# Mixer: the next tile's nt scores in banks 3 and 4, a later wait for their mask, and two gate products in the next tile

**Trace summary.** The page is one execution under the profiler, slowest core; times in us unless marked ns, Lnnn a source line. Parts: engine busy times, 40 slices in busy tenths (PEclk is TensorE's granted clock), DMA queues, the critical chain, the costliest instruction groups (busy, mean ns, idle before and its releaser), DMA issues. The chain is left out here.

```text
span 3428.9 us, 73171 instructions
## 1 busy us (share of the span) xinstructions
PE 3117.6 (91%) x31104; PEld 2718.9 (79%) x31104; DVE 1643.0 (48%) x2519; ACT 932.5 (27%) x1782; POOL 319.0 (9%) x325
## 2 busy tenths in 40 slices
PE   5999999999999998959888888888867999969998
PEld 5999899999999997537777777777734888758886
DVE  7576554466344443235656565656413322244443
ACT  3476544342122220002322222223212111121111
POOL 5000000000000001011313131313100000000000
PEclk9999999999999999979999999999976999989999
DMA  4011322232443226342333333332441333241221
GB/s 116 26 50 42 104 89 79 86 114 72 67 89 94 71 91 228 127 127 78 86 91 86 90 81 96 86 90 61 115 157 45 123 114 111 92 166 56 73 73 43
DMA packets 397504, 316.00 MB, mean 92 GB/s; under 512 B 91040, under 2 KB 365728, under 8 KB 396224
## 3 DMA queue, kind: packets, MB, share of 16 engines
q1 hardware_dynamic: 374960, 303.38, 29.9%
q0 software_dynamic: 2304, 8.39, 0.6%
q10 hardware_dynamic: 19984, 0.35, 0.3%
HBM read 191.97 MB, written 120.09 MB: 91 GB/s over the span
## 5 line engine op out<-in xcount | busy, mean ns | idle before, releaser
L1116 PE MATMUL in_ps<-in_hT_high,in_w_high 128*128 128x420 f32 x2080 | 753.4, 362 | 7.5 <-POOL in_hT_low L501 7.5
L1116 PE MATMUL in_ps<-in_hT_high,in_w_low 128*128 128x420 f32 x2080 | 736.7, 354 | 0.0
L1116 PE MATMUL in_ps<-in_hT_low,in_w_high 128*128 128x420 f32 x2080 | 736.6, 354 | 0.0
L1116 PEld LDWEIGHTS in_ps<-in_hT_high,in_w_high 128*128 128x128 f32 x2080 | 393.3, 189 | 32.9 <-issue 22.1
L1116 PEld LDWEIGHTS in_ps<-in_hT_low,in_w_high 128*128 128x128 f32 x2080 | 392.8, 189 | 13.1 <-issue 6.4
L1116 PEld LDWEIGHTS in_ps<-in_hT_high,in_w_low 128*128 128x128 f32 x2080 | 393.0, 189 | 7.4
L2991 PE MATMUL mixo_ps<-mixo_w_high,mixo_y_high 128*128 128x512 f32 x512 | 160.8, 395 | 17.4 <-DVE mixo_w_low L2967 17.4
L2991 PE MATMUL mixo_ps<-mixo_w_low,mixo_y_high 128*128 128x512 f32 x512 | 162.1, 397 | 0.0
L2991 PE MATMUL mixo_ps<-mixo_w_high,mixo_y_low 128*128 128x512 f32 x512 | 160.8, 395 | 0.0
L1764 ACT ACTIVATE mixp_tu_inv<-mixp_ps 128x512 f32<-128x512 f32 (+1 forms) x170 | 94.4, 555 | 232.3 <-PE mixp_ps L1865 231.0
L2205 DVE TENSOR_TENSOR mixp_qi<-mixp_ps,mixc_eye 128x256 f32<-128x256 f32 x170 | 69.6, 421 | 177.2 <-PE mixp_ps L1865 174.7
(11 more groups left out here) (470 smaller groups left out, 5855.6 us busy)
## 6 DMA issues: line engine op xcount, KB each, us to landing
pc<-in_outs SPq DMA_DIRECT2D x270, 208.0 KB, 2.0
in_w_tile<-in_w_in_dram SPq DMA_DIRECT2D x52, 512.0 KB, 4.0
mixp_rw_in<-pc SPq DMA_DIRECT2D x16, 1024.0 KB, 5.4
mixo_y_in<-yt SPq DMA_DIRECT2D x16, 1024.0 KB, 6.2
mixp_gate_io<-pc SPq DMA_DIRECT2D x48, 256.0 KB, 2.8
mixp_hg_in<-pc SPq DMA_DIRECT2D x16, 768.0 KB, 4.6
yt<-mixp_gate_io SPq DMA_DIRECT2D x16, 768.0 KB, 4.4
pc<-in_full SPq DMA_DIRECT2D x8, 1040.0 KB, 6.2
```

What stands on the lines that cost most here:

```text
L1116: last = pe.matmul(o, left(a, k), right(b, k), start=p is passes[0], stop=p is passes[-1])
```

**Timings so far.**

| what | value |
|---|---|
| time, median of 3 runs (lowest to highest) | 3445.0 us (3444.5 to 3445.54) |
| profiled execution: span, first to last instruction | 3428.9 us |
| mean granted TensorE clock, as a share of full speed | 0.964 |
| PE busy | 3117.6 us, 91% |
| DVE busy | 1643.0 us, 48% |
| ACT busy | 932.5 us, 27% |
| POOL busy | 319.0 us, 9% |
| stretch 1800 to 2440 us, in the mixer (640 us): PE, DVE, ACT, POOL busy | 554.66, 373.85, 180.92, 159.25 us |

**Task.**

```python
def step(S, inp):
    r_t, w_t, k_t, v_t, kk_t, a_t = inp
    sa = jnp.einsum('bhvk,bhk->bhv', S, -kk_t)
    S = S * w_t[:, :, None, :] + sa[..., None] * (kk_t * a_t)[:, :, None, :] + v_t[..., None] * k_t[:, :, None, :]
    return S, jnp.einsum('bhvk,bhk->bhv', S, r_t)
...
y = ((y - m) * lax.rsqrt(var + RWKV_LN_EPS)).reshape(Bsz, T, D_GROUP) * ln_g + ln_b
bonus = jnp.sum(r * k * r_k, axis=-1, keepdims=True) * v
y = y + bonus.reshape(Bsz, T, D_GROUP)
...
yb = yb * jax.nn.silu(gb)
yd = yd * jax.nn.silu(gd)
```

**Modification.** The nt scores go into banks 3 and 4 instead of 0 and 1. TensorE's `tu_level(2)` no longer waits for `nt_qt`; that wait stands behind it, in front of the token products, and the wait for the previous tile's ScalarE steps stands only in front of the second chunk. On VectorE the last two gate products (`y_hgrn`, `y_rwkv`) get a step counter of their own, and they run in the next tile behind `bonus_v`; the store of the tile waits for that counter. VectorE's first two tiles are written out, and its loop makes one trip less; the products of the last tile stand behind its loop.

```diff
@@ -1221,7 +1221,10 @@
             'qi4_0_0', 'qi4_1_0', 'b_key0', 'bonus_v', 'qi8_0_0', 'qi8_1_0', 'att_own0', 'att_0', 'att',
             'qi16_0_0', 'qi16_1_0', 'qi32_0_0', 'qi32_1_0', 'rhs0_0', 'h_smid0', 'h_decay0', 'h_state0',
             'sa0_0', 'wkv_sum0', 'wkv0', 'h_smid1', 'h_decay1', 'h_states', 'rhs1_0', 'sa1_0', 'wkv_sum1',
-            'wkv1', 'yb_centred', 'yb_normed', 'yd_normed', 'yb_bonus', 'y_hgrn', 'y_rwkv',
+            'wkv1', 'yb_centred', 'yb_normed', 'yd_normed', 'yb_bonus',
+        ],
+        'vector_last': [
+            'y_hgrn', 'y_rwkv',
         ],
         'scalar': [
             'tu2_0_0', 'tu2_1_0', 'v_tok0', 'k_key0', 'tu4_0_0', 'tu4_1_0', 'hk_key0', 'hv_tok0', 'tu8_0_0',
@@ -1529,6 +1532,7 @@
         a_s = Steps(sem("scalar_steps"), "scalar", table)
         g_s = Steps(sem("pool_steps"), "pool", table)
         back_steps = (pe_s, v_s, a_s, g_s)
+        v_l = Steps(sem("vector_last_steps"), "vector_last", table)
 
         pe_f = Steps(sem("pe_front_steps"), "pe_front", table)
         v_f = Steps(sem("vector_front_steps"), "vector_front", table)
@@ -1626,7 +1630,8 @@
 
             def store(i, j):
 
-                sync.wait_ge(*v_s.at("y_rwkv"))
+                v_l.iteration(i)
+                sync.wait_ge(*v_l.at("y_rwkv"))
                 sync.wait_ge(*v_f.before())
                 settle()
                 sync.dma_start(yt[0][4:YT, :, bass.ds(i * TT, TT)].rearrange("t p m -> p t m"),
@@ -1662,8 +1667,8 @@
             i = PROMPT - 1
             at_tile(i)
             store(i, i % NB)
-            at_tile(PROMPT)
-            sync.wait_ge(*v_s.at("y_rwkv"))
+            v_l.iteration(PROMPT)
+            sync.wait_ge(*v_l.at("y_rwkv"))
             sync.dma_start(yt[1][4:YT, :, :].rearrange("t p m -> p t m"), gate_io[PROMPT % NB][:, :, 0:TS]).then_inc(stored, 16)
             sync.wait_ge(turned_out, 4)
             out = []
@@ -2005,7 +2010,7 @@
 
                 pe.wait_ge(*a_f.at("yc_ln"))
                 settle()
-                scores(0, khat[j], j).then_inc(*pe_f.did("nt"))
+                scores(3, khat[j], j).then_inc(*pe_f.did("nt"))
 
             def body(j, n, more, state, coming):
                 jn, nn = next_of(j, n)
@@ -2022,6 +2027,8 @@
                     for k in range(NCH):
                         if m == 2:
                             pe.wait_ge(*v_f.at(f"qi2_{k}_{rows[-1].start}", 1))
+                            if k:
+                                pe.wait_ge(*a_s.before())
                         else:
                             pe.wait_ge(*v_s.at(f"qi{m}_{k}_{rows[-1].start}"))
                         settle()
@@ -2030,10 +2037,10 @@
                         of_chunk(1, 4 * L, qi, uinv, k).then_inc(*pe_s.did(f"tu{m}_{k}"))
 
                 pe.wait_ge(*g_f.at(f"u0{rows[-1].start}", 1))
-                pe.wait_ge(*v_f.at("nt_qt", 1))
-                pe.wait_ge(*a_s.before())
                 settle()
                 tu_level(2)
+                pe.wait_ge(*v_f.at("nt_qt", 1))
+                settle()
 
                 by_head(3, chan(rv[j]), eye, HEAD)
                 by_head(4, chan(bneg[j]), eye, HEAD)
@@ -2329,7 +2336,7 @@
 
             def head_nt():
                 vec.wait_ge(*pe_f.at("nt"))
-                masked(0, nt_qt, "nt_qt")
+                masked(3, nt_qt, "nt_qt")
 
             def front():
                 in_ready(vec, 0, 0)
@@ -2344,7 +2351,13 @@
                 head_nt()
                 front_norm(0)
 
-            def body(j, n, more, state, coming):
+            _, _, bstt_l, _, _, _ = makers(v_l)
+
+            def finish(j):
+                bstt_l(gate_io[j][:, 8:12, :], yd[:, :, :], 0.5, gate_io[j][:, 8:12, :], MUL, MUL, "y_hgrn")
+                bstt_l(gate_io[j][:, 0:4, :], yb[:, :, :], 0.5, gate_io[j][:, 0:4, :], MUL, MUL, "y_rwkv")
+
+            def body(j, n, more, state, coming, i, earlier):
                 jn, nn = next_of(j, n)
                 wkv, _, hg_s = state
 
@@ -2365,7 +2378,11 @@
                 for r in rows:
                     bcopy(b_key[r].rearrange("p c q v -> p (c q v)"), ps[r, 4, 0:NCH * 256], f"b_key{r.start}")
                 vec.wait_ge(*pe_s.at("bonus"))
+                vec.wait_ge(*v_s.before())
                 btt(bv[:, :, :], four(0), rv[j], MUL, "bonus_v")
+                if earlier:
+                    v_l.iteration(i - 1)
+                    finish(1 - j)
                 qi_level(8)
                 vec.wait_ge(*pe_s.at("h_att"))
                 for r in rows:
@@ -2432,15 +2449,28 @@
                 btt(yd[:, :, :], yd[:, :, :], yd2[:, :, :], MUL, "yd_normed")
                 bown()
                 btt(yb[:, :, :], yb[:, :, :], bv[:, :, :], ADD, "yb_bonus")
-                bstt(gate_io[j][:, 8:12, :], yd[:, :, :], 0.5, gate_io[j][:, 8:12, :], MUL, MUL, "y_hgrn")
-                bown()
-                bstt(gate_io[j][:, 0:4, :], yb[:, :, :], 0.5, gate_io[j][:, 0:4, :], MUL, MUL, "y_rwkv")
                 if more:
                     front_norm(jn)
 
             v_s.start(vec)
             v_f.start(vec)
-            each_tile(vec, front, body)
+            v_l.start(vec)
+            at_tile(-1)
+            front()
+            for i in range(NB):
+                at_tile(i)
+                body(i % NB, 0, True, prompt, prompt, i, i > 0)
+            with vec.Fori(1, PROMPT // NB - 1) as n:
+                for j in range(NB):
+                    at_tile(NB * n + j)
+                    body(j, n, True, prompt, prompt, NB * n + j, True)
+            for i in range(PROMPT - NB, TILES):
+                at_tile(i)
+                body(i % NB, i // NB, i < PROMPT, states[i // PROMPT], states[(i + 1) // PROMPT], i, True)
+            v_s.iteration(TILES)
+            vec.wait_ge(*v_s.before())
+            v_l.iteration(PROMPT)
+            finish(PROMPT % NB)
             for n, turned in enumerate(turns):
                 vec.wait_ge(turn_pe, n + 2)
                 for k in range(2):
```

**Outcome.** Run time went down by 0.67%.

The changed kernel took 3417.94 us (median of 6 runs, 3406.49 to 3424.27), the kernel before 3444.75 us beside it (6 runs, 3432.63 to 3445.54). The ratio is 0.9933, 95% interval 0.9916 to 0.9951: 23.1 us less (0.0067 of 3444.75), between 17 and 29 us. In a later measurement of both kernels the ratio was 0.9934 (0.9918 to 0.9951). The kernel is faster, by more than was forecast; its median lies just under the low end of the forecast's range (3418 us).

A forecast was written before the change was run, and what follows sets the result against it. The prediction took TensorE to set the pace in the mixer, stopping at tile starts for VectorE's mask. It summed 3445.0 - 18.7 + 2.2 = 3428.5, say 3429 us, range 3418 to 3440.

The forecast's parts named there:

- The main cause: At tile starts, TensorE's wait for VectorE's mask before tu2, 18.7 us in 11 of 17 tiles, should vanish; 2 us kept.
- VectorE must follow: With TensorE 1.6 us earlier, VectorE's level-4 qi would be the next limit; moving two products, 1.3 us, about makes up.
- The tiles that open a loop trip: Their longer idle at the start, 2.95 us in the row shown, was taken as instructions arriving after the jump; no gain.
- the later store of the tile only shifts transfers: At the tile's end, the delayed store was said to move only transfers needed a tile later; no time was counted.
- The sum: Whole kernel: 3445.0 less 18.7 us of mask wait plus 2.2 us kept gives 3428.5, say 3429 us.
- The way to slower: TensorE gets two more issue pauses of 1.23 us in each of 17 tiles: 42 us, kernel 3470 us; slower 0.07.

**Why the prediction was right in kind and too small.**

**The main cause.** TensorE waited at a tile's start for VectorE's mask of the nt scores. The forecast took 18.7 us of it out of 11 tiles and kept 2.2 us. The trace bears this out: idle in front of the level-2 products fell from 36.2 to 18.6 us over 16 tiles, by 17.6 us, to exactly zero in every tile that does not open a loop trip. With only this wait put back, 17.9 us of idle returned and the kernel took 3427.18 us, a ratio of 0.9969 to the kernel before instead of 0.9933: about 12 us of time, 5 to 20 us by the two intervals. The later store, below, is a second cause. By idle in the traces the wait is the larger one; by times the two can't be ranked.

**VectorE must follow: right in the trace.** The forecast said that with TensorE early VectorE's qi of level 4 would become the next limit, and moved two gate products out of its way. With them back at the end of their own tile, and the store with them, TensorE waited 13.6 us for qi in front of the level-4 products, with them moved 2.7 us. In time the two kernels are not told apart (0.9954 and 0.9933, with overlapping intervals). In their new place the gate products hold nothing up: TensorE never waits for qi in front of the level-8 products behind them. One of the two takes 1475 ns there instead of 692, which the forecast did not see.

**The tiles that open a loop trip: right.** The forecast counted no gain there. They kept their idle, 3.1 us each.

**What failed: "the later store of the tile only shifts transfers".** It was counted as nothing. The store delayed alone, with no other edit in the kernel before, took 3427.58 us beside 3444.04 us, 18.3 us off (interval 12 to 24 us). The trace shows how about 8 us of this come about: the store's 768 KB met the transfer that brings TensorE's next 16 KB of instructions, which then started near 11 us of the tile instead of 9.8 us, and TensorE paused (idle that ends with no other engine, listed as "issue") in the products of the HGRN2 part, 7.5 and 8.9 us in all in two profiles, 0.3 us with the store delayed alone, 1.0 and 1.5 us after the whole change. The remainder of the 18.3 us is not located. The Trainium skill, "Runtime: NRT & Kernel Launch", section "Instruction fetch mechanics", says that code streams in 16 KiB blocks through a DMA queue of the sequencer and that the cost of crossing a block is "mostly hidden"; the block size agrees with the 16.4 KB here, but these pauses of 0.4 to 1.5 us are not hidden.

**The two gains together.** Apart they are about 12 and 18 us, together 23 us, and the intervals are too wide to say how they add up. Two things in the traces speak for an overlap. Without the wait TensorE can reach its code transfer before the store comes: a kernel with the wait gone, the gate products left out and the store issued early paused only 2.9 us in the HGRN2 products. It was as fast as the changed one (0.9937 and 0.9934), but it does less work on VectorE, so this equality proves little. And in the changed kernel the store, now later still, meets the next code transfer: over all products of the tiles its pauses came to 21.7 and 28.0 us, against 24.9 and 25.6 before and 17.5 with the store delayed alone. What the HGRN2 products gained, other products lost. With the gate products and the store back at the end of their own tile, and the wait gone, the pauses in the HGRN2 products were 9.8 us: what counts is whether the store or the code comes first.

**The sum.** Over 16 tiles the changed kernel is 17.0 us shorter (mean of two profiles each, 920.2 less 903.2), close to the 16.5 us forecast, but of other terms: 17.7 us of the wait and about 7 us of pauses in the HGRN2 products gained, 2.7 us of waits for qi, about 5 us in front of the next tile's sums and 2 to 3 us elsewhere given back, and 2.5 us of shorter matmul time. That the sum comes out so near is luck: the terms that were left out cancel. The mixer as a whole, with its first and last tile, is 18.1 us shorter. The measured 23 us is more than this; its interval begins at 17 us, and executions of one kernel differ by up to 19 us beside each other. Whether the last 5 to 6 us are in the change or in the spread is open.

**The way to slower** was two more pauses for code in each tile, 1.23 us each, as the code meets other transfers differently. The meeting is real, but the pauses went in one place and came in another, and their time stayed at about 25 us in all. The price was also misread: the 90.8 us in 74 pauses behind it are mostly the idle of weight loads, counted beside that of matmuls (74.1 us in 68); TensorE's matmuls stood still for 41.2 us in 40 pauses of this kind in the whole mixer, the starts of loop trips among them, 1.0 us each.

**What to carry to other kernels.**

A wait that stands in front of work that doesn't need it is priced by its idle time, and the engine that released it must be made to follow, or the next wait takes the idle back (13.6 of 17.6 us here). A store that nothing waits for is not free: when it starts decides what it collides with, and on an engine that runs through much code in small instructions (here about 125 matmuls a transfer of code) the instruction transfers are among the victims. Moving it can end one collision and begin another, so pauses are counted over the whole tile and not only where they were seen first. When two edits move the same pair of events apart, measure each alone and both together: here 12 and 18 us alone stand against 23 us together.

**What the runs showed of the hardware.**

- TensorE's code arrives in transfers of 16.4 KB, of about 1 us each, about ten a tile; where one started one to two microseconds late (near 11 instead of 9.8 us of the tile), TensorE stood still for 0.4 to 1.5 us, listed as "issue". About 125 matmuls with their weight loads pass between the places of two such pauses (products 267 and 392 of a tile, for one). The transfer that comes in time for product 392 starts with TensorE at product 287 to 314, the late one at 334 to 366: in these rows the code is asked for less than one such block ahead.
- A VectorE product of two operands took 1475 ns instead of 692 where GpSimd's bonus bias ran at the same time, and that one 1388 ns instead of 1039 (means of 17; with the gate products put back at their old place 679 and 1041 ns).
- At the first products after the jump back of a loop TensorE is idle 2.8 to 3.6 us, with or without the wait for the mask. The same section of the Trainium skill says that a taken branch out of the held blocks forces a fetch; a code transfer landing 1.9 to 2.3 us before each of these restarts agrees, and no run here unrolled the loop.
- The unchanged kernel took 3427.86 to 3444.55 us on one chip, 3438.3 to 3452.45 us on another and 3430.9 to 3450.05 us on a third.
